# Last stage of an encoder block: three tiles in flight, one product left in PSUM, two wide passes on GpSimd, stage weights loaded under the last expert

### What is the reference?

```python
for i in range(DEPTH):      # DEPTH is 1
    ...                     # convolution and pooling branches
    x = x + expert_choice_ffn(rms_norm(x, norm2_g[i]), ...)     # 16 experts, scatter-add into x
    g = sigmoid(rms_norm(x, norm3_g[i]) @ w_ple_gate[i] + b_ple_gate[i])
    e = rms_norm(p[i] @ w_ple[i], ple_norm_g[i])     # p: 256 channels per token
    x = x + g * e
return rms_norm(x, final_g)
```

### What was edited?

In the last stage:

- The loads of its weights stand in GpSimd's queue behind the last scatter of expert 14 of experts 0 to 15, and the gain product on VectorE comes ahead of barrier 7. The buffers lie where the experts' even weight slot was. The first four tiles of x and p are loaded ahead of the barrier too.
- Sums of squares go to junk buffers. The epsilon rides in an extra column for the norms of x, and the factor 1/1024 in the scale of the square, so that GpSimd needs only the power for these two.
- The embedding product stays in PSUM banks 6 and 7: ScalarE squares it there, all 1024 columns at once, and VectorE reads it there in one pass that multiplies by 1/rms and by the gate. The gate product has two pairs of banks, and its sigmoid is one pass of 1024 columns.
- GpSimd multiplies the gate by the embedding norm's gain (f32, 128x1024) and scales x to bf16 (128x1024). The cast of p goes from ScalarE to VectorE.
- The order on each engine is set so that the first norm of tile i+2, the gate of tile i and the last norm of tile i-1 are under way together.

```diff
-NF = 5
+NF = 4
...
-    wtop = Bump(nc, base, 186 * K, 206 * K)
-    Wpg = wtop.take("Wpg", [128, 8, D], BF16)
-    Wple = wtop.take("Wple", [128, 2, D], BF16)
-
-    fb = Bump(nc, base, 8 * K, 186 * K)
+
+    fw = Bump(nc, base, 8 * K, 56 * K)
+    Wpg = fw.take("Wpg", [128, 8, D], BF16)
+    Wple = fw.take("Wple", [128, 2, D], BF16)
+    x2 = [fw.take("x2_%d" % i, [128, D + 8], F32) for i in range(NF)]
+    ptf = [fw.take("ptf%d" % i, [128, 256], F32) for i in range(NF)]
+    fb = Bump(nc, base, 56 * K, 206 * K)
     pgb = fb.take("pgb", [128, D], F32)
     fgb = fb.take("fgb", [128, D], F32)
-    ptf = [fb.take("ptf%d" % i, [128, 256], F32) for i in range(NF)]
-    x2 = [fb.take("x2_%d" % i, [128, D], F32) for i in range(NF)]
     h3 = [fb.take("h3_%d" % i, [128, D], BF16) for i in range(2)]
     h3T = [fb.take("h3T%d" % i, [128, D], BF16) for i in range(2)]
     pbf = [fb.take("pbf%d" % i, [128, 256], BF16) for i in range(2)]
     pT = [fb.take("pT%d" % i, [128, 256], BF16) for i in range(2)]
     gt = [fb.take("gt%d" % i, [128, D], F32) for i in range(2)]
-    e1 = [fb.take("e1_%d" % i, [128, D], F32) for i in range(2)]
-    x3 = [fb.take("x3_%d" % i, [128, D], F32) for i in range(2)]
+    t2 = [fb.take("t2_%d" % i, [128, D], F32) for i in range(2)]
+    x3 = [fb.take("x3_%d" % i, [128, D + 8], F32) for i in range(2)]
     ot = [fb.take("ot%d" % i, [128, D], F32) for i in range(NF)]
+    junk = [fb.take("junk%d" % i, [128, D + 8], BF16) for i in range(3)]
...
+        def load_f(i):
+            e.dma_start(out=x2[i % NF][:, 0:D], in_=ACC[i * 128:(i + 1) * 128, :]).then_inc(sem["fx%d" % (i % NF)], 16)
+            e.dma_start(out=ptf[i % NF][:], in_=p_in[i * 128:(i + 1) * 128, :]).then_inc(sem["fp%d" % (i % NF)], 16)
+
+
+        e.wait_ge(sem["sc0"], 16 * NE)
+        e.wait_ge(sem["sc1"], 16 * NE)
+        for i in range(NF):
+            load_f(i)
         barrier(e, 7)
-        e.dma_start(out=pgb[:], in_=gains[3, :].partition_broadcast(128)).then_inc(sem["su"], 16)
-        e.dma_start(out=fgb[:], in_=gains[4, :].partition_broadcast(128)).then_inc(sem["su"], 16)
-        for i in range(32 + NF - 1):
-            if i < 32:
-                sl = i % NF
-                if i >= NF:
-                    e.wait_ge(sem["x3"], i - NF + 1)
-                    e.wait_ge(sem["pbf"], i - NF + 1)
-                e.dma_start(out=x2[sl][:], in_=ACC[i * 128:(i + 1) * 128, :]).then_inc(sem["fx%d" % sl], 16)
-                e.dma_start(out=ptf[sl][:], in_=p_in[i * 128:(i + 1) * 128, :]).then_inc(sem["fp%d" % sl], 16)
-            j = i - (NF - 1)
-            if j >= 0:
-                e.wait_ge(sem["ot"], j + 1)
-                e.dma_start(out=out[j * 128:(j + 1) * 128, :], in_=ot[j % NF][:]).then_inc(sem["fo%d" % (j % NF)], 16)
+        e.dma_start(out=pgb[:], in_=gains[3, :].partition_broadcast(128)).then_inc(sem["gn"], 16)
+        e.dma_start(out=fgb[:], in_=gains[4, :].partition_broadcast(128)).then_inc(sem["gn"], 16)
+        for i in range(32):
+            if i >= 1 and i + NF - 1 < 32:
+                e.wait_ge(sem["x3"], i)
+                e.wait_ge(sem["pbf"], i)
+                load_f(i + NF - 1)
+            e.wait_ge(sem["ot"], i + 1)
+            e.dma_start(out=out[i * 128:(i + 1) * 128, :], in_=ot[i % NF][:]).then_inc(sem["fo%d" % (i % NF)], 16)
...
+            if ex == NE - 2:
+                e.wait_ge(sem["dn"], 8 * (NE - 1))
+                for k in range(8):
+                    e.dma_start(out=Wpg[:, k, :], in_=w_pg[k * 128:(k + 1) * 128, :]).then_inc(sem["wf"], 16)
+                for k in range(2):
+                    e.dma_start(out=Wple[:, k, :], in_=w_ple[k * 128:(k + 1) * 128, :]).then_inc(sem["wf"], 16)
         for k in range(4):
             e.wait_ge(sem["sc%d" % k], 16 * NE)
         barrier(e, 7)
-        for k in range(8):
-            e.dma_start(out=Wpg[:, k, :], in_=w_pg[k * 128:(k + 1) * 128, :]).then_inc(sem["wf"], 16)
-        for k in range(2):
-            e.dma_start(out=Wple[:, k, :], in_=w_ple[k * 128:(k + 1) * 128, :]).then_inc(sem["wf"], 16)
-
-        nroot = [0]
-
-        def root(i, f, src, made):
-
-            c = 8 * (i % 4) + 2 * f
-            e.wait_ge(sem[src], i + 1)
-            e.tensor_scalar(out=col(c + 1), in0=col(c), scalar1=1.0 / D, scalar2=EPS, op0=ALU.mult, op1=ALU.add).then_inc(sem["fm"], 1)
-            nroot[0] += 1
-            e.wait_ge(sem["fm"], nroot[0])
-            e.tensor_tensor(out=col(c + 1), in0=col(c + 1), in1=mhalf[:, 0:1], op=ALU.pow).then_inc(sem[made], 1)
-
-        root(0, 0, "fq", "fr")
+
+        def first(i):
+
+            c = 8 * (i % 4)
+            e.wait_ge(sem["fq"], i + 1)
+            e.tensor_tensor(out=col(c + 1), in0=col(c), in1=mhalf[:, 0:1], op=ALU.pow).then_inc(sem["fr"], 1)
+            e.wait_ge(sem["fr"], i + 1)
+            if i >= 2:
+                e.wait_ge(sem["trf"], 2 * i - 2)
+            e.tensor_scalar(out=h3[i % 2][:], in0=x2[i % NF][:, 0:D], scalar1=col(c + 1), scalar2=None, op0=ALU.mult).then_inc(sem["h3"], 1)
+
+        def last(i):
+            c = 8 * (i % 4)
+            e.wait_ge(sem["oq"], i + 1)
+            e.tensor_tensor(out=col(c + 5), in0=col(c + 4), in1=mhalf[:, 0:1], op=ALU.pow).then_inc(sem["or"], 1)
+
+        first(0)
+        first(1)
+        e.wait_ge(sem["gn"], 32)
         for i in range(32):
-            if i + 1 < 32:
-                root(i + 1, 0, "fq", "fr")
-            root(i, 1, "eq", "er")
-            root(i, 2, "oq", "or")
+            c = 8 * (i % 4)
+            e.wait_ge(sem["sig"], i + 1)
+            e.tensor_tensor(out=gt[i % 2][:], in0=gt[i % 2][:], in1=pgb[:], op=ALU.mult).then_inc(sem["gtp"], 1)
+            e.wait_ge(sem["eq"], i + 1)
+            e.tensor_scalar(out=col(c + 3), in0=col(c + 2), scalar1=EPS, scalar2=None, op0=ALU.add).then_inc(sem["em1"], 1)
+            e.wait_ge(sem["em1"], i + 1)
+            e.tensor_tensor(out=col(c + 3), in0=col(c + 3), in1=mhalf[:, 0:1], op=ALU.pow).then_inc(sem["er"], 1)
+            if i >= 1:
+                last(i - 1)
+            if i + 2 < 32:
+                first(i + 2)
+        last(31)
...
         def final_transposes(i):
-            e.wait_ge(sem["h3"], i + 1)
-            e.wait_ge(sem["pbf"], i + 1)
             if i >= 1:
                 e.wait_ge(sem["tcp"], 2 * i)
+            e.wait_ge(sem["h3"], i + 1)
             r = None
             for k in range(8):
                 r = e.transpose(out=psb(0)[:, k * 128:(k + 1) * 128], in_=h3[i % 2][:, k * 128:(k + 1) * 128], identity=ident_bf[:])
             r.then_inc(sem["trf"], 1)
+            e.wait_ge(sem["pbf"], i + 1)
             for k in range(2):
                 r = e.transpose(out=psb(1)[:, k * 128:(k + 1) * 128], in_=pbf[i % 2][:, k * 128:(k + 1) * 128], identity=ident_bf[:])
             r.then_inc(sem["trf"], 1)
@@ -559,19 +581,23 @@
         final_transposes(0)
         for i in range(32):
             s2 = i % 2
-            e.wait_ge(sem["tcp"], 2 * i + 2)
-            for h in range(2):
-                if i >= 1:
-                    e.wait_ge(sem["sig"], 2 * i - 1 + h)
-                    e.wait_ge(sem["e1"], 2 * i - 1 + h)
-                for k in range(8):
-                    e.matmul(psf(2 + h), lhsT=h3T[s2][:, k * 128:(k + 1) * 128], rhs=Wpg[:, k, h * 512:(h + 1) * 512], start=(k == 0), stop=False)
-                e.matmul(psf(2 + h), lhsT=ones_row[0:1, :], rhs=bple_row[0:1, h * 512:(h + 1) * 512], start=False, stop=True).then_inc(sem["pgm"], 1)
-                for k in range(2):
-                    r = e.matmul(psf(4 + h), lhsT=pT[s2][:, k * 128:(k + 1) * 128], rhs=Wple[:, k, h * 512:(h + 1) * 512], start=(k == 0), stop=(k == 1))
-                r.then_inc(sem["pgm"], 1)
             if i + 1 < 32:
                 final_transposes(i + 1)
+            e.wait_ge(sem["tcp"], 2 * i + 2)
+            if i >= 2:
+                e.wait_ge(sem["sig"], i - 1)
+            r = None
+            for h in range(2):
+                for k in range(8):
+                    e.matmul(psf(2 + 2 * s2 + h), lhsT=h3T[s2][:, k * 128:(k + 1) * 128], rhs=Wpg[:, k, h * 512:(h + 1) * 512], start=(k == 0), stop=False)
+                r = e.matmul(psf(2 + 2 * s2 + h), lhsT=ones_row[0:1, :], rhs=bple_row[0:1, h * 512:(h + 1) * 512], start=False, stop=True)
+            r.then_inc(sem["gm"], 1)
+            if i >= 1:
+                e.wait_ge(sem["t2"], i)
+            for h in range(2):
+                for k in range(2):
+                    r = e.matmul(psf(6 + h), lhsT=pT[s2][:, k * 128:(k + 1) * 128], rhs=Wple[:, k, h * 512:(h + 1) * 512], start=(k == 0), stop=(k == 1))
+            r.then_inc(sem["em"], 1)
...
+        def square_x2(i):
+            e.wait_ge(sem["fx%d" % (i % NF)], 16 * (i // NF + 1))
+            if i >= 1:
+                e.wait_ge(sem["fq"], i)
+            e.activation(out=junk[0][:, 0:D + 1], in_=x2[i % NF][:, 0:D + 1], func=AF.Square, scale=1.0 / 32,
```

(156 more changed lines are left out.)

### Where does the old version spend its time?

One profiled execution on the slowest core, in us unless ns is written; L12 is line 12 of the kernel. 1 busy time (PEld: TensorE's weight loads), 2 busy tenths in 40 slices (PEclk: granted clock), 3 DMA queues, 4 the chain that ended last, 5 costly groups with the idle time before them and its releaser, 6 DMA issues.

```text
span 3043.7 us, 28629 instructions; the slowest of 8 cores (3025.1 to 3043.7 us)
## 1 busy us (share of the span) xinstructions
PE 2002.2 (66%) x9160; PEld 897.1 (29%) x9160; DVE 1234.3 (41%) x1524; ACT 805.1 (26%) x1263; POOL 659.0 (22%) x577
## 2 busy tenths in 40 slices
PE   3758777783758877774000988788788783656655
PEld 1323333331323333332000444334343331222221
DVE  2466543332466633334998221111111110444444
ACT  2302133333311223333000221111111111444444
POOL 1000000000000000001100556565565561122222
PEclk9879988886979988887555999899899897777777
DMA  8130022115112012223400899999999996122221
GB/s 165 49 51 5 0 70 61 48 65 124 56 20 44 1 30 68 70 70 126 136 0 14 231 295 270 284 291 264 288 291 266 292 271 128 63 85 87 78 94 50
DMA packets 109394, 373.02 MB, mean 123 GB/s; under 512 B 10944, under 2 KB 15808, under 8 KB 109248
## 3 DMA queue, kind: packets, MB, share of 16 engines
q1 hardware_dynamic: 85344, 300.07, 31.1%
q0 software_dynamic: 23904, 71.12, 13.2%
HBM read 316.43 MB, written 75.50 MB: 129 GB/s over the span
## 4 chain that ended last, share of the span: by engine, by line
PE 32%; DMA 26%; DVE 20%; ACT 9%; issue 7%; POOL 6%; DVEq 0%; ACTq 0%; POOLq 0%; SPq 0%
PE ps L372 13%; DMA stage<-w_exp_gate 11%; DMA stage<-w_exp_down 6%; PE ps L407 5%; DMA stage<-w_exp_up 5%; PE ps L468 4%; DVE ti L943 2%; DVE affT L945 2%; POOL we L273 2%; DVE tv L941 2%; DMA WA<-w_in 2%; PE ps L453 2%; POOL st L345 2%; DVE e L1000 1%; PE ps L539 1%
## 5 line engine op out<-in xcount | busy, mean ns | idle before, releaser
L273 POOL CAST we<-stage 128x2048 bf16<-128x2048 f32 x192 | 374.5, 1952 | 841.0 <-DMA stage<-w_exp_gate 709.8
L372 PE MATMUL ps<-hT,WA 128*128 128x512 bf16 x1792 | 428.7, 399 | 61.4 <-POOLq L205 32.1
L407 PE MATMUL ps<-vpad,dg 128*128 128x512 bf16 x992 | 235.1, 400 | 102.4 <-DVE dg L845 102.4
L372 PEld LDWEIGHTS ps<-hT,WA 128*128 128x128 bf16 x1792 | 181.1, 102 | 295.8 <-issue 106.8
L520 PE MATMUL ps<-xgT,we 128*128 128x512 bf16 x1024 | 244.8, 382 | 4.4 <-POOL we L273 3.4
L539 PE MATMUL ps<-we,hidT 128*128 128x512 bf16 x1024 | 244.4, 397 | 1.7 <-DVE hidT L967 1.5
L525 PE MATMUL ps<-xgT,we 128*128 128x512 bf16 x1024 | 241.9, 379 | 0.0
L967 DVE TENSOR_TENSOR hidT<-ps,sge 128x512 bf16<-128x512 f32 x128 | 88.6, 692 | 360.4 <-PE ps L525 340.9
L568 PE MATMUL ps<-Wpg,h3T 128*128 128x512 bf16 x512 | 176.5, 507 | 39.3 <-DVE pT L990 39.3
L468 PE MATMUL ps<-Wout,mg 128*128 128x512 bf16 x512 | 163.5, 495 | 19.3 <-DVE mg L919 19.3
L696 ACT ACTIVATE sge<-ps 128x512 f32<-128x512 f32 x128 | 76.4, 597 | 365.1 <-PE ps L520 359.3
(11 more groups left out here) (144 smaller groups left out, 2619.5 us busy)
## 6 DMA issues: line engine op xcount, KB each, us to landing
stage<-w_exp_gate SPq DMA_DIRECT2D x64, 1024.0 KB
stage<-w_exp_up SPq DMA_DIRECT2D x64, 1024.0 KB
stage<-w_exp_down SPq DMA_DIRECT2D x64, 1024.0 KB
xtA<-x SPq DMA_DIRECT2D x40, 512.0 KB, 5.4
acc_scr<-x1t SPq DMA_DIRECT2D x32, 512.0 KB, 2.7
x<-acc_scr SPq DMA_DIRECT2D x32, 512.0 KB, 4.2
out<-ot SPq DMA_DIRECT2D x32, 512.0 KB, 3.0
xtC<-x SPq DMA_DIRECT2D x24, 512.0 KB, 5.4
```

The costliest lines, as they stand in the source:

```text
L273: e.tensor_copy(out=WE[ex % 2][c // 4][:, 2 * (c % 4):2 * (c % 4) + 2, :], in_=stage[ch % NST][:]).then_inc(sem["wc"], 1)
L372: r = e.matmul(psf(bank), lhsT=W[:, k, c0:c0 + 128], rhs=hT[:, k, b * 512:(b + 1) * 512], start=(k == 0), stop=(k == 7))
L407: r = e.matmul(psf(Q % 4), lhsT=dg[Q % 2][:, k, :], rhs=vpad[:, i, b * 512 + k: b * 512 + k + 512], start=(k == 0), stop=(k == 30))
```

### How fast was the old version?

| what | value |
|---|---|
| median of 3 runs (lowest, highest) | 3047.28 us (3045.01, 3048.25) |
| profiled execution: its own time, its span | 3045.33 us, 3043.7 us |
| spans of the 8 cores | 3025.1 to 3043.7 us |
| barrier before the last stage passed, about | 2551.0 us |
| busy from 2700 to 2800 us: PE, DVE, ACT, POOL | 61.30, 41.71, 47.81, 22.60 us |
| granted TensorE clock, DMA share in it | 0.74, 0.25 |

### Faster or slower?

The kernel now needs 0.99% more time.

| what | before | changed |
|---|---|---|
| runs compared | 3045.01 to 3048.25 us | 3076.13 and 3077.84 us |
| span of the profiled core | 3043.7 us | 3074.6 us (core 6; the eight cores 3061.0 to 3074.6) |
| first gate matmul of the last stage, that core | 2593.1 us | 2566.4 us |
| from there to the end of the span, per tile, that core (all eight) | 14.1 us (13.9 to 14.2) | 15.9 us (15.8 to 15.9) |
| GpSimd busy from 2700 to 2800 us | 22.60 us | 43.34 us |

The changed kernel takes 1.0099 times the time of before, 95% interval 1.0070 to 1.0128: about 30 us more. The forecast was 2836 us.

What follows compares the result with a forecast made beforehand. The prediction took dependencies to bound the old last stage and GpSimd, at 8.2 us a tile, the new one: 188 us off the tiles plus 25 us at the start, 213 us less, gives 2836 us, range 2790 to 2905 us.

Steps and rivals of the forecast that it cites:

- the 188 us for the tiles: Last stage: 32 tiles, each 5.9 us shorter, falling from 14.1 to 8.2 us, take off 188 us.
- The change overlaps three tiles, so the period should fall to that of the fullest engine: Last stage: three overlapped tiles bring the period from 14.1 us to the fullest engine's, GpSimd's 8.2 us a tile.
- The price of the scaling on GpSimd: Last stage: scaling x on GpSimd was estimated at 1.1 us, from its cast of 2048 elements in 1.95 us.
- The price of the gate product on GpSimd: Last stage: the two-input gate product on GpSimd was estimated at 2.3 us.
- 8.2 us a tile as the floor: Last stage: GpSimd's own work of about 6 us plus up to 2.5 us of turns was put at 8.2 us.
- turns between GpSimd and VectorE: Last stage: wide passes of the two engines take turns; two such passes a tile can add up to 2.5 us.
- TensorE near 8 us with shorter idle stretches: Last stage: TensorE needs about 6 us a tile at high clock, 11 at low; shorter idle stretches bring near 8.
- 25 us saved at the start: Start of last stage: weights loaded under expert 15 nearly hide a 30.8 us wait; 25 us counted as saved.
- What was to cost part of the gain: Start of last stage: the last scatters queue behind the weight loads and the gain product delays the barrier; 25 us saved remains.
- The way to a slower kernel: Last stage: GpSimd's two wide passes cost far more and hold VectorE; 15 us a tile, about 3055 us; slower 0.03.

### Why was the prediction wrong?

- **The direction and the 188 us for the tiles: wrong.** The step that failed is "The change overlaps three tiles, so the period should fall to that of the fullest engine". It summed the work of each engine and never followed the new orders from queue to queue. Main cause of the slowdown: in the changed kernel TensorE transposes tile i+2 before the gate matmuls of tile i+1, and GpSimd does the gate product of tile i+1 before it scales tile i+3 to bf16. So every tile waits for the whole chain of scaling, transposes, gate matmuls, sigmoid, gate product, 1/sqrt, next scaling: 15.2 us or more in the trace, 15.9 us on average, against 13.8 to 14.1 us a tile before. With the transposes alone moved behind the gate matmuls, all work the same, a tile took 11.0 us and the kernel 0.9606 of the time of before instead of 1.0099.
- **The price of the scaling on GpSimd: too low.** It was put at 1.1 us from a plain cast and measures 2.86 us, also with VectorE idle. It lies on the chain: back on ScalarE at 1.16 us, nothing else moved, a tile took 13.7 us and the kernel 0.9885 of before (3011 to 3023 us). That alone decides between faster and slower than before, but not between 3020 and 2836 us. As the order alone decides it as well, the slowdown needs both, and the larger part is the order's: 4.8 us a tile (15.9 to 11.0) against 2.2 (15.9 to 13.7).
- **The price of the gate product on GpSimd: right,** 2.3 us said, 2.38 measured.
- **8.2 us a tile as the floor: not reached in any run.** With TensorE's transposes behind all matmuls of the tile before, it was 10.4 us, and 10.3 with the loads of x freed from waiting behind stores as well. With the transposes behind the gate matmuls and the scaling on ScalarE it was 9.3 us (9.0 to 9.6). The 8.2 counted up to 2.5 us a tile for turns between GpSimd and VectorE. The size is about right: at 10.3 us a tile VectorE's sum, cast and last norm took 1.6 us a tile longer on the chain than alone. But it was counted as GpSimd's load; it holds up the copies behind those passes in VectorE's queue, and so TensorE. GpSimd's own passes are 7.1 us a tile (2.86 + 2.35 + 0.22 + 0.57 + 0.55 + 0.55), not 6. That VectorE's longer passes and TensorE's slow matmuls make up most of the way from 8.2 to 10.3 us is read from one trace, and no run took the gate product off GpSimd to show it.
- **TensorE near 8 us with shorter idle stretches: did not come about,** since the idle stretches did not get shorter: the granted clock was 0.73 from 2700 to 2800 us (0.74 before) and the engine waited 8.0 us a tile. With the transposes behind the embedding matmuls the clock was 0.83 to 0.85, at 10.4 us a tile.
- **25 us saved at the start: right in size.** Between the traces it was 26.7 us; with the loads put behind the barrier again the kernel took about 25 us more, and its gate matmuls began 20.5 us later on average over the cores. What was to cost part of the gain is only partly borne out: the barrier is passed 5.0 us later than before, but the gain product does not delay it, as it ends at 2544.7 us and the last scatter, which the barrier waits for, lands at 2551.8 us. Nor does the queueing behind the weights explain that scatter: with the weights loaded behind the barrier it took 9.5 to 13.9 us on the eight cores, against 8.5 to 11.7 in the changed kernel and 6.7 to 8.0 before. What makes it longer stays open.
- **The way to a slower kernel: half right.** It named GpSimd's passes and a tile of 15 us; the tile did take 15 to 16 us, but the order of the queues did most of it, and a slower kernel was given a chance of 0.03. Cost and order together are needed: either one mended alone made the kernel faster than before.
- **Small slips in the sums:** about 6 and 2.5 us make 8.5 a tile, not 8.2; 213 us off the median of 3047.3 is 2834, not 2836, and 15 us a tile gives about 3051 us, not 3055. None of them matters here.

### What carries over to other kernels?

How many tiles are in flight is not read from the buffers. Follow one result through every queue that it passes, note which tile each engine handles next, and see by how many tiles the index has moved when the circle closes; the sum of the durations on the circle divided by that number bounds the period, however idle the engines look. In the changed kernel it was 15.2 us or more for one tile; in the kernel with the transposes behind the embedding matmuls and the stores issued later, 20.45 us for two, and its tile took 10.3 us. Where each of two engines shows long idle time released by the other, as here TensorE by GpSimd's scaling and GpSimd by the sigmoid (8.0 and 8.2 us a tile), look for such a circle before making any pass cheaper. A wide pass given to GpSimd is priced by its own form, and by what stands behind the VectorE pass that it may hold. A load that shows in the chain is not yet what sets the period: with the loads of x out of the chain the tile became 0.1 us shorter.

### What did the runs show of the hardware?

- GpSimd's multiplication of 1024 f32 columns by one value a partition, bf16 out, takes 2.86 us, while its cast of 2048 f32 columns to bf16 takes 1.95 us: 2.8 against 0.95 ns a column. The Trainium skill, "GPSIMD Engine Reference", section "Engine selection", has one-input operations on GpSimd as roughly line-rate. If VectorE's pace is taken for that (1.23 us for the sum of two f32 tiles of 1024 columns, 1.2 ns a column), the cast agrees and this multiplication does not. A product of two f32 tiles of 1024 columns took 2.35 us, less than that.
- VectorE is not always held to the end of a GpSimd pass. In the changed kernel the sum of x, begun 0.37 us into the scaling, took 1.82 us instead of 1.23 and ended 0.67 us before it; timeline, changed kernel:

```profile
2820.04 2.86 POOL L352 TENSOR_SCALAR h<-x,st 128x1024 bf16<-128x1024 f32 x1 [0.23 <-POOL st L348]
2820.41 1.82 DVE L1048 TENSOR_TENSOR x<-t,x 128x1024 f32<-128x1024 f32 x1 [0.17 <-DVE t L1043]
2822.16 0.89 DVE L1016 CAST pbf<-ptf 128x256 bf16<-128x256 f32 x1
```

The cast behind it, of 256 columns, took 0.89 us here, near the end of the scaling. In the kernel with only the transposes moved behind the gate matmuls the same three passes met in another order; timeline of that kernel:

```profile
2749.86 1.22 DVE L1048 TENSOR_TENSOR x<-t,x 128x1024 f32<-128x1024 f32 x1 [0.17 <-DVE t L1043]
...
2750.12 3.81 POOL L352 TENSOR_SCALAR h<-x,st 128x1024 bf16<-128x1024 f32 x1 [0.23 <-POOL st L348]
2751.00 0.28 DVE L1016 CAST pbf<-ptf 128x256 bf16<-128x256 f32 x1
```

There the scaling is the later one and takes 0.95 us longer, about what was left of the sum (0.96): it ends where a pass of 2.86 us would that began when the sum ended. Read so, the cast, 0.28 us, fell on its very start and was not held up. The scaling seems to hold VectorE for parts of its time only, while the gate product held a pass for 2.1 of its 2.38 us. Which parts is open, and both readings are from single tiles.
